# One merged first stage (conditioning vector, norm, pooling sums and the first head pair's projections), and an attention loop turned round by one stage

## The chip, the cores and the metric

The kernel runs on one core of a Trainium2 chip. The metric is the device time of one execution in microseconds, read as the median of several runs; lower is better.

## The reference

The kernel computes one layer on x of shape (1, 2048, 1024). Only its first half bears on this change:

```python
mods = silu(c) @ w_ada + b_ada        # shift1, scale1, gate1, shift2, scale2, gate2, 1024 each
h    = rms_norm(x, g1) * (1 + scale1) + shift1
proj = h @ w_in                       # q | k | v | p | gate_sb | gate_pool
o_sb   = stick_breaking_attention(q, k, v)             # 8 heads of 64
pooled = trailing_mean(p, windows 2, 4, 8, 16) - p     # 4 groups of 128 channels
o_pool = (pooled @ pool_w) * pool_scale
merged = sigmoid(gate_sb) * (o_sb @ w_branch_sb) + sigmoid(gate_pool) * (o_pool @ w_branch_pool)
x = x + gate1 * (merged @ w_out)
# then the mixture of experts with shift2, scale2, gate2, and a last norm
```

All arrays are float32. A large product is made of three fp32r products: each operand is split into a high part (a rounded copy) and a low part (operand minus high part), and high*high, high*low and low*high are summed.

## The kernel before, in words

The program is a chain of phases with a barrier of all engines between two of them. Inside a phase each engine runs its own list of instructions in order, and semaphores tie the lists together. No scheduler moves anything: the order is the order of the code.

1. `modulation_phase` ("ada"): 8 MB of `w_ada` come in four transfers, one for each 512 columns of shift1 and scale1. TensorE sums half of the 1024 rows of c and VectorE adds up the other half; the result, broadcast to 128 partitions, is `mod1`.
2. `front_phase` ("fr"): for 16 tiles of 128 tokens: square and root on ScalarE, h on VectorE (two passes over 128x1024), eight transposes on TensorE (`turn`), a copy to `hT` on ScalarE. For each chunk of 512 tokens (last chunk of the sequence first) eight pieces of `hT` (128 channels x 512 tokens) are split and multiplied into four sums, the four pooling groups: 12 matmuls per piece. The sliding means and their small product `map_group` follow one chunk behind. `hT` is also written to `hT_dram`.
3. `attention_phase` ("att"): a hardware loop `Fori(0, PAIRS)` over four head pairs. Its body is first the projections of the pair (pieces are read again from `hT_dram`, split again, and multiplied into q, k and v: 9 matmuls per piece, 32 pieces), then the attention of the pair: 40 steps of scores, sigmoid (ScalarE), a scan on VectorE (`prod`), transposes (`turn`) and the weighting with v (`weigh`). Pieces 0 to 2 of the next pair are prepared late in the attention of this one. The weights of pairs 1 to 3 are loaded and split by GpSimd (POOL); those of pair 0 by ScalarE and VectorE at the start of the phase.
4. `branches_phase` ("mix"), the output projection, the routing, the experts and the last norm. They are not changed but for the start of "mix".

The start of a row of shift2, scale2, gate1 and gate2 (`mod2`, `gate2`) is made in the front phase: GpSimd clears both, and SyncE loads the bias into partition 0. `branches_phase` then adds products to them.

Of the kernel before, what the change touches and what calls it, by code (L numbers as in the profile page):

```python
# [24 lines left out]
ds = bass.ds  # L25
# [93 lines left out]
def modulation_phase(nc, ins, const, mod1, c_act):  # L119


    N = 2 * D // BANK
    WIDE = KD // 2
    with ExitStack() as stack:
        s = Scope(nc, stack, "ada")
        part, summed = s.sb("part", [P, N, BANK]), s.sem("summed")
        w = s.sb("w", [P, N, KD, BANK])
        c_col, c_sig = s.sb("c_col", [P, KD]), s.sb("c_sig", [P, KD])
        c_wide = s.sb("c_wide", [P, WIDE, P])
        g = s.sb("g", [P, D])  # L130
        out = s.ps("out", [P, N, BANK])
        w_loaded = s.sems("w_loaded", N)
        c_loaded, b_loaded, g_loaded = s.sem("c_loaded"), s.sem("b_loaded"), s.sem("g_loaded")
        sig_done, act_done, wide_done = s.sem("sig_done"), s.sem("act_done"), s.sem("wide_done")
        product_done, added, scaled = s.sem("product_done"), s.sem("added"), s.sem("scaled")
        w_ada = ins["w_ada"][0].rearrange("(p k) n -> p k n", k=KD)
        block = stack.enter_context(nc.Block())

        @block.sync
        def _(sp):  # L140
            for n in range(N):
                sp.dma_start(w[:, n], w_ada[:, :, n * BANK:(n + 1) * BANK]).then_inc(w_loaded[n], 16)
            sp.dma_start(mod1[:], ins["b_ada"][0:1, 0:2 * D].partition_broadcast(P)).then_inc(b_loaded, 16)
            sp.dma_start(g[:], ins["norm1_g"][0:1].partition_broadcast(P)).then_inc(g_loaded, 16)

        @block.scalar
        def _(act):
            act.dma_start(c_col[:], ins["c"][0].rearrange("(p k) -> p k", k=KD)).then_inc(c_loaded, 16)
            act.wait_ge(c_loaded, 16)
            act.activation(c_sig[:], c_col[:], ACT.Sigmoid).then_inc(sig_done, 1)  # L150

        @block.tensor
        def _(pe):
            pe.wait_ge(wide_done, WIDE)
            for n in range(N):
                pe.wait_ge(w_loaded[n], 16)
                for k in range(WIDE):
                    pe.matmul(out[:, n], c_wide[:, k], w[:, n, k], start=(k == 0), stop=False)

                pe.wait_ge(summed, (n + 1) * (KD - WIDE))  # L160
                pe.matmul(out[:, n], const["ones"][:], part[:, n], start=False, stop=True).then_inc(product_done, 1)

        @block.vector
        def _(dve):
            dve.wait_ge(sig_done, 1)
            dve.tensor_tensor(c_act[:], c_col[:], c_sig[:], ALU.mult).then_inc(act_done, 1)
            dve.wait_ge(act_done, 1)
            for k in range(WIDE):
                dve.tensor_scalar(c_wide[:, k], const["ones"][:], c_act[:, k:k + 1], None, ALU.mult).then_inc(wide_done, 1)

            def add(n):
                if n == 0:
                    dve.wait_ge(b_loaded, 16)
                dve.wait_ge(product_done, n + 1)
                columns = mod1[:, n * BANK:(n + 1) * BANK]
                dve.tensor_tensor(columns, columns, out[:, n], ALU.add).then_inc(added, 1)

            for n in range(N):
                dve.wait_ge(w_loaded[n], 16)
                for k in range(WIDE, KD):  # L180
                    if k == WIDE:
                        dve.tensor_scalar(part[:, n], w[:, n, k], c_act[:, k:k + 1], None, ALU.mult).then_inc(summed, 1)
                    else:

                        dve.wait_ge(summed, n * (KD - WIDE) + k - WIDE)
                        dve.scalar_tensor_tensor(part[:, n], w[:, n, k], c_act[:, k:k + 1], part[:, n],
                                                 ALU.mult, ALU.add).then_inc(summed, 1)
            for n in range(N):
                add(n)
            dve.wait_ge(added, N)  # L190
            dve.wait_ge(g_loaded, 16)
            scale = mod1[:, D:2 * D]
            dve.scalar_tensor_tensor(scale, scale, 1.0, g[:], ALU.add, ALU.mult).then_inc(scaled, 1)
            dve.wait_ge(scaled, 1)


def front_phase(nc, ins, const, mod1, mod2, gate2, hT_dram, opT_dram, hT_stored):

    CHUNKS, TC = SEQ // BANK, BANK // P
    RING = 4
    L = BANK + PAD  # L210
    with ExitStack() as stack:
        s = Scope(nc, stack, "fr")
        PARTS = ("high", "low")
        x, h = s.sb("x", [P, 2, D]), s.sb("h", [P, 2, D])
        junk = s.sb("junk", [P, D])
        ssq, rms, rstd = s.sb("ssq", [P, 2]), s.sb("rms", [P, 2]), s.sb("rstd", [P, 2])
# [1816 lines left out]
```

## Time and profile before

| | before |
|---|---|
| median of 3 runs | 2762.98 us (2762.14 to 2766.31) |
| the profiled execution, own time | 2763.07 us |
| its span, first to last instruction | 2761.1 us |
| TensorE busy | 2449.2 us (89%) |
| VectorE busy | 1639.6 us (59%) |
| ScalarE busy | 1295.3 us (47%) |
| GpSimd busy | 452.3 us (16%) |
| mean granted TensorE clock | 0.936 of full speed |

Busy shares are averages over the whole program; the change touches its first 990 us. TensorE's matmuls are pipelined, so two of them overlap in the records, and what one costs is the distance between two starts. The granted clock stands at 1.0 for 2.4 GHz and at 0.5 for 1.2 GHz.

### The profile page before, as it was taken

The numbers are of one execution on the slowest core, as the hardware profiler recorded it, in microseconds if no ns is written. First come the engines' busy times: TensorE is split into PE (matmuls) and PEld (weight loads), VectorE is DVE, ScalarE is ACT, GpSimd is POOL, SyncE is SP. The second block draws the span as 40 slices with busy tenths as digits, with TensorE's granted clock in tenths as the row PEclk, the third lists the DMA queues.
The fourth block names the chain that finished last, engine by engine and source line by source line (L and its number), as shares of the span: only waits on it lengthen the run. The fifth ranks groups of instructions, "written<-read, shape, count | busy, mean of one in ns | idle before, by whom it ended". The sixth has DMA issues, their size and how long they took to land. (4 is left out here: it accounts for less than half of the span.)

```text
span 2761.1 us, 38288 instructions
## 1 busy us (share of the span) xinstructions
PE 2449.2 (89%) x11726; PEld 1876.0 (68%) x11727; DVE 1639.6 (59%) x1641; ACT 1295.3 (47%) x1839; POOL 452.3 (16%) x447
## 2 busy tenths in 40 slices
PE   4978999999999979999999799759999999999940
PEld 2757557556566558787878588748888888888830
DVE  5754764855846744545453444468567865568839
ACT  3523664754746732323232222217556755557724
POOL 1000200101000035343443011001101111111122
PEclk7989999999999989999999899869999999999975
DMA  7425114023031055554544444248678986579897
GB/s 252 156 85 144 39 31 116 20 60 91 5 91 44 13 190 175 174 186 148 187 151 126 151 157 157 97 172 328 255 285 308 401 326 237 225 286 401 345 356 324
DMA packets 233503, 503.43 MB, mean 182 GB/s; under 512 B 20162, under 2 KB 136898, under 8 KB 208707
## 3 DMA queue, kind: packets, MB, share of 16 engines
q1 hardware_dynamic: 190820, 365.39, 37.5%
q0 software_dynamic: 28384, 103.82, 11.0%
q10 hardware_dynamic: 14208, 33.04, 3.1%
q8 instruction: 53, 0.87, 0.1%
q14 instruction: 38, 0.31, 0.0%
HBM read 417.78 MB, written 84.41 MB: 182 GB/s over the span
## 5 line engine op out<-in xcount | busy, mean ns | idle before, releaser
L1652 DVE TENSOR_TENSOR moe_low<-moe_raw,moe_high 128x2048 fp32r<-128x2048 f32 x192 | 431.2, 2287 | 76.6 <-ACT moe_high L1753 76.6
L1753 ACT CAST moe_high<-moe_raw 128x2048 fp32r<-128x2048 f32 x192 | 357.3, 1911 | 51.9 <-issue 36.3
L860 DVE TENSOR_TENSOR_SCAN att_prod<-att_stay,att_prod,all_causal 128x512 f32<-128x512 f32 x192 | 241.5, 1311 | 43.9 <-ACT att_stay L760 43.6
L961 PE MATMUL mix_gate_ps<-mix_hT_high,mix_wg_high 128*128 128x512 f32 x512 | 201.3, 393 | 28.2 <-DVE mix_hT_low L1071 17.3
L672 PEld LDWEIGHTS att_turned<-all_ident,att_prod 128*128 128x128 f32 x1088 | 122.1, 146 | 127.8 <-DVE att_prod L860 101.1
L962 PE MATMUL mix_gate_ps<-mix_hT_low,mix_wg_high 128*128 128x512 f32 x512 | 200.2, 391 | 0.0
L963 PE MATMUL mix_gate_ps<-mix_hT_high,mix_wg_low 128*128 128x512 f32 x512 | 200.2, 391 | 0.0
L804 DVE TENSOR_TENSOR att_piece_low<-att_x,att_piece_high 128x512 fp32r<-128x512 f32 x131 | 90.2, 690 | 182.4 <-ACT att_piece_high L724 181.2
L769 ACT COPY att_prodT<-att_turned 128x512 f32<-128x512 f32 (+3 forms) x320 | 154.7, 532 | 80.9 <-PE att_turned L672 79.9
L1100 DVE TENSOR_TENSOR mix_gate<-mix_gate,mix_branch_ps 128x512 f32<-128x512 f32 x64 | 43.9, 686 | 242.9 <-PE mix_branch_ps L963 242.9
L672 PE MATMUL att_turned<-all_ident,att_prod 128*128 128x128 f32 x1088 | 165.9, 292 | 15.9 <-DVE att_prod L860 13.2
L760 ACT ACTIVATE att_stay<-att_z 128x512 f32<-128x512 f32 (+3 forms) x320 | 154.0, 536 | 35.7 <-PE att_z L660 35.0
L724 ACT CAST att_piece_high<-att_x 128x512 fp32r<-128x512 f32 x131 | 81.4, 623 | 158.5 <-PE att_z L636 95.9
L1687 PE MATMUL moe_gate<-moe_high,moe_hT_high 128*128 128x512 f32 x352 | 143.8, 409 | 8.2 <-DVE moe_low L1652 8.2
L685 PE MATMUL att_acc<-att_prodT,att_dv 128*64 128x512 f32 (+3 forms) x640 | 150.0, 556 | 0.0
L1056 ACT ACTIVATE mix_gate<-mix_gate_ps 128x512 f32<-128x512 f32 x64 | 38.3, 598 | 232.2 <-PE mix_gate_ps L963 232.2
L1687 PE MATMUL moe_up<-moe_high,moe_hT_high 128*128 128x512 f32 x352 | 143.1, 406 | 0.0
L1687 PE MATMUL moe_down<-moe_high,moe_act_hT_high 128*128 128x512 f32 x352 | 140.1, 398 | 2.8 <-DVE moe_act_hT_low L1845 2.8
L1688 PE MATMUL moe_gate<-moe_low,moe_hT_high 128*128 128x512 f32 x352 | 140.0, 398 | 0.0
L1689 PE MATMUL moe_gate<-moe_high,moe_hT_low 128*128 128x512 f32 x352 | 139.9, 397 | 0.0
L1688 PE MATMUL moe_down<-moe_low,moe_act_hT_high 128*128 128x512 f32 x352 | 139.8, 397 | 0.0
L1689 PE MATMUL moe_down<-moe_high,moe_act_hT_low 128*128 128x512 f32 x352 | 139.7, 397 | 0.0
(286 smaller groups left out, 5523.8 us busy)
## 6 DMA issues: line engine op xcount, KB each, us to landing
moe_raw<-in_w_exp_gate SPq DMA_DIRECT2D x64, 1024.0 KB, 7.2
moe_raw<-in_w_exp_up SPq DMA_DIRECT2D x64, 1024.0 KB, 8.7
moe_raw<-in_w_exp_down SPq DMA_DIRECT2D x64, 1024.0 KB, 7.8
att_x<-hT_rows SPq DMA_DIRECT2D x132, 256.0 KB, 3.2
mix_raw_g<-in_w_in SPq DMA_DIRECT2D x64, 512.0 KB, 4.0
y_rows<-moe_y ACTq DMA_DIRECT2D x44, 512.0 KB, 8.2
mix_raw_mod<-in_w_ada POOLq DMA_DIRECT2D x32, 512.0 KB, 5.3
y_rows<-moe_zero SPq DMA_DIRECT2D x21, 512.0 KB
```

The costliest lines, as they stand in the source:

```text
L672: mm = pe.transpose(turned[:, h, b * P:(b + 1) * P], prod[:, n % PROD_RING, h, b * P:(b + 1) * P], const["ident"][:])
L760: act.activation(stay[:, n % 2, h, 0:m * P], z[:, 2 * (n % 2) + h, 0:m * P], ACT.Sigmoid, scale=-HD ** -0.5).then_inc(stay_done, 1)
L769: act.copy(prodT[u % 2][:, h, lead:CHUNK, i * P:(i + 1) * P], turned[:, h, 0:m * P].rearrange("p (b t) -> p b t", t=P)).then_inc(prodT_don ...
L860: dve.tensor_tensor_scan(prod[:, n % PROD_RING, h, 0:m * P], stay[:, n % 2, h, 0:m * P], mask, start, ALU.mult, ALU.max).then_inc(prod_don ...
L961: pe.matmul(to, w[0][:, k], x[0][:, k], start=(k == 0), stop=False)
L962: pe.matmul(to, w[0][:, k], x[1][:, k], start=False, stop=False)
L963: mm = pe.matmul(to, w[1][:, k], x[0][:, k], start=False, stop=(k == blocks - 1))
L1652: eng.tensor_tensor(low[:, c], raw[:, c], high[:, c].bitcast(F32), ALU.subtract).then_inc(low_done[c], 1)
L1687: pe.matmul(to, x[0][:, k], w_high, start=(k == 0), stop=False)
L1688: pe.matmul(to, x[0][:, k], w_low, start=False, stop=False)
L1689: mm = pe.matmul(to, x[1][:, k], w_high, start=False, stop=(k == 2 * k_half - 1))
L1753: act.copy(high[:, c], raw[:, c]).then_inc(high_done[c], 1)
```

## The change

- `modulation_phase` is gone. Its work opens the new `front_phase`. `w_ada` comes in eight transfers, one for each row index k, and for each k four matmuls write four strips of 32 partitions of one PSUM bank (`proj[strip(j), 0]`, weights `c_wide` of 32 columns). Four transposes turn the result so that shift and scale are one number per partition (`mods`).
- x tiles are only scaled by 1/rms on VectorE (`scale_rows`), before the transposes; shift and scale are applied by one VectorE instruction per piece on the transposed PSUM tile (`make_piece`), which writes `hT`, a ring of two pieces. GpSimd stores each piece by itself.
- The stage has seven sums per chunk, four pooling groups and q, k, v of the first pair: 21 matmuls per piece. Each sum has one PSUM bank; the eighth bank (`scratch`) is shared by the transposes and the small product of the pooling.
- In `attention_phase` the projections of the first pair, their weight loads and their piece loads are gone. The loop is `Fori(0, PAIRS - 1)` with the attention of pair g first and the projections of pair g + 1 behind it; the attention of the last pair stands behind the loop.
- Clearing `mod2` and `gate2` and the two bias loads move to the start of `branches_phase`, ahead of the first loads there on SyncE and on GpSimd.

The core of the diff (the loop over k, the loop over n and `make_piece` stand in the lists of TensorE and VectorE; the last two pieces are of `branches_phase`):

```diff
-def modulation_phase(nc, ins, const, mod1, c_act):
+def front_phase(nc, ins, const, c_act, queries, keys, vT, hT_dram, opT_dram, hT_stored):
+    RING, AHEAD, H_RING, ADA_RING = 4, 3, len(hT_stored), 3
+            def load_ada(k):
+                if k >= ADA_RING:
+                    sp.wait_ge(ada_used, k - ADA_RING + 1)
+                sp.dma_start(w_ada[:, k % ADA_RING], ada_rows[:, k, 0:2 * D]).then_inc(ada_loaded[k % ADA_RING], 16)
+            def load_raw(b):
+                if b >= 2:
+                    sp.wait_ge(w_low, b - 1)
+            for k in range(KD):
+                pe.wait_ge(ada_loaded[k % ADA_RING], 16 * (k // ADA_RING + 1))
+                for j in range(N):
+                    mm = pe.matmul(proj[strip(j), 0], c_wide[:, k], w_ada[:, k % ADA_RING, j * BANK:(j + 1) * BANK],
+                                   start=(k == 0), stop=(k == KD - 1))
+            for n in range(PIECES):
+                if n + AHEAD < PIECES:
+                    turn(n + AHEAD)
+                project(n)
+            def make_piece(n):
+                dve.wait_ge(turn_done, n + 1)
+                if n >= H_RING:
+                    dve.wait_ge(hT_stored[n % H_RING], 16 * (n // H_RING))
+                dve.tensor_scalar(hT[:, n % H_RING], scratch[:], mods[:, 2 + k // 4, k % 4:k % 4 + 1],
+                                  mods[:, k // 4, k % 4:k % 4 + 1], ALU.mult, ALU.add).then_inc(h_done, 1)
+                dve.wait_ge(piece_high, n + 1)
+                low(piece[1][:, n % RING], hT[:, n % H_RING], piece[0][:, n % RING]).then_inc(piece_low, 1)
...
-            with pe.Fori(0, PAIRS) as g:
+            turn_dv(0, 0)
+            turn_dv(0, 1)
+            with pe.Fori(0, PAIRS - 1) as g:
+                attend(g)
+                projections(g + 1)
+            attend(PAIRS - 1)
...
         def _(sp):
+            sp.wait_ge(zeroed, 2)
+            sp.dma_start(mod2[0:1], ins["b_ada"][0:1, 2 * D:5 * D]).then_inc(b_loaded, 16)
+            sp.dma_start(gate2[0:1], ins["b_ada"][0:1, 5 * D:]).then_inc(b_loaded, 16)
...
+            pool.memset(mod2[:], 0.0).then_inc(zeroed, 1)
+            pool.memset(gate2[:], 0.0).then_inc(zeroed, 1)
+            pool.wait_ge(b_loaded, 32)
             with pool.Fori(0, NB) as b:
```

Where the loop's branch stands in TensorE's list is the first place that matters. Before, the end of the body is the last `weigh`, and behind the branch the body begins again with the projections (the first two blocks here, the end and the start of the body):

```order
L685 MATMUL att_acc<-att_prodT,att_dv 64x256 x2
L685 MATMUL att_acc<-att_prodT,att_dv 64x128 x2
L613 REGISTER_ALU
L613 COMPARE_AND_BRANCH
L517 UNCONDITIONAL_BRANCH
```

```order
L613 UNCONDITIONAL_BRANCH
L613 ISA
L633 ISA
L636 MATMUL att_z<-att_piece_high,att_w_high 128x512
L636 MATMUL att_z<-att_piece_low,att_w_high 128x512
```

Now the body ends with the projections (`turn_dv(1)` last), and the last attention follows the branch:

```order
L651 MATMUL att_turned<-att_piece_high,att_w_low 128x512
L631 REGISTER_ALU
L636 MATMUL att_acc<-all_ident,att_dvT 128x128 x4
L725 REGISTER_ALU
L725 COMPARE_AND_BRANCH
L675 MATMUL att_z<-qkv_k_high,qkv_q_high 128x512 x2
```

The branch has moved from the passage attention-to-projections to the passage projections-to-attention, and it is passed three times instead of four.

The second place is SyncE's queue at the program's start. Before (L142 to L144 load the modulation's data, L275 is x and L280 a column block of `w_in`):

```order
L142 DMA ada_w<-in_w_ada 128x8x512 x4
L143 DMA mod<-in_b_ada 128x2048
L144 DMA ada_g<-in_norm_g 128x1024
L124 UNCONDITIONAL_BRANCH
L268 UNCONDITIONAL_BRANCH [waits barrier_Pool_Activation_PE_DVE_SP_release]
L275 DMA fr_x<-in_x 128x1024
L280 DMA fr_raw<-in_w_in 128x8x128
```

Now, L194 is a row index of `w_ada`, L189 x, L199 a column block of `w_in`:

```order
L194 DMA fr_early<-in_w_ada 128x2048 x3
L189 DMA fr_x<-in_x 128x1024 x4
L199 DMA fr_raw<-in_w_in 128x8x128 x2
L194 DMA fr_early<-in_w_ada 128x2048 [waits fr_ada_used]
L199 DMA fr_raw<-in_w_in 128x8x128 [waits fr_w_low]
L194 DMA fr_early<-in_w_ada 128x2048 [waits fr_ada_used]
L199 DMA fr_raw<-in_w_in 128x8x128 [waits fr_w_low]
```

The pair of the last two lines comes five times in all; the loads of the modulation now stand in one queue with x and with the split of the weights.

## Rows read from the trace of the kernel before

**Rows 1.** Stages up to the first attention: length, busy time (count) by engine, PEclk, DMA
```profile
0.00:65.64 65.64, 29.75 (x81) 16.41 (x82) 34.31 (x48) 19.88 (x32) 7.81 (x35) 0.77 0.70 245
65.64:184.40 118.76, 110.92 (x494) 86.73 (x494) 77.71 (x114) 53.85 (x97) 2.69 (x3) 0.98 0.38 133
202.60:216.80 14.20, 0.00 (x1) 0.00 (x1) 4.39 (x6) 5.03 (x7) 0.00 (x0) 0.50 0.66 185
216.80:284.60 67.80, 67.80 (x294) 55.93 (x295) 25.92 (x39) 23.77 (x41) 0.89 (x1) 0.97 0.48 132
```

**Rows 2.** Timeline, program's start: start, duration, engine, line, instruction
```profile
13.49 0.49 DVE L182 TENSOR_SCALAR ada_part<-ada_w,all_c_act 128x512 f32<-128x512 f32 x1 [6.35 <-DMA ada_w<-in_w_ada]
...
28.92 0.49 DVE L182 TENSOR_SCALAR ada_part<-ada_w,all_c_act 128x512 f32<-128x512 f32 x1 [2.26 <-DMA ada_w<-in_w_ada]
...
65.64 0.76 PE L323 MATMUL fr_proj<-fr_piece_high,fr_w_high 128*128 128x512 f32 x1
```

**Rows 3.** DMA issues up to 240 us: count, size, microseconds to landing
```profile
fr_raw<-in_w_in SPq DMA_DIRECT2D x4, 512.0 KB, 4.7
```

**Rows 4.** Timeline of TensorE in the front phase: pitches
```profile
71.60 0.40 PE L323 MATMUL fr_proj<-fr_piece_high,fr_w_low 128*128 128x512 f32 x1
...
72.94 0.39 PE L323 MATMUL fr_proj<-fr_piece_low,fr_w_high 128*128 128x512 f32 x1
...
77.83 0.39 PE L323 MATMUL fr_proj<-fr_piece_low,fr_w_high 128*128 128x512 f32 x1
...
170.93 0.39 PE L323 MATMUL fr_proj<-fr_piece_high,fr_w_low 128*128 128x512 f32 x1
...
172.26 0.40 PE L323 MATMUL fr_proj<-fr_piece_low,fr_w_high 128*128 128x512 f32 x1
```

**Rows 5.** Timeline of TensorE in the attention: `weigh` in two column halves
```profile
395.64 1.08 PE L685 MATMUL att_acc<-att_prodT,att_dv 128*64 128x512 f32 x4
396.65 0.66 PE L672 MATMUL att_turned<-all_ident,att_prod 128*128 128x128 f32 x4
```

**Rows 6.** VectorE, groups by line, 36 to 203 us: busy, mean ns, idle before
```profile
L433 DVE TENSOR_TENSOR fr_piece_low<-fr_hT,fr_piece_high 128x512 fp32r<-128x512 f32 x32 | 20.7, 686 | 27.5 <-ACT fr_piece_high L378 27.5
```

**Rows 7.** Timeline, end of the front phase and start of attention
```profile
186.50 0.71 DVE L477 TENSOR_TENSOR fr_sums<-fr_pT 128x527 f32<-128x527 f32 x1 [7.05 <-ACT fr_pT L390]
...
202.60 0.06 DVE L834 MEMSET att_vT<- 128x1 f32 x1 [5.84 <-PEq L211]
...
216.80 0.80 PE L636 MATMUL att_z<-att_piece_high,att_w_high 128*128 128x512 f32 x1 [17.91 <-DVE att_piece_low L804]
```

**Rows 8.** Timeline, pair 0, from its projections to its attention
```profile
284.16 0.39 PE L636 MATMUL att_turned<-att_piece_high,att_w_low 128*128 128x512 f32 x1
...
286.66 1.28 ACT L760 ACT_TABLE_LOAD   x1
...
291.51 1.75 PE L672 MATMUL att_turned<-all_ident,att_prod 128*128 128x128 f32 x7 [0.75 <-ACT att_dv L739]
```

**Rows 9.** Timeline, the loop's branch between pairs (0 to 1, and 2 to 3)
```profile
405.19 1.28 ACT L724 ACT_TABLE_LOAD   x1 [2.15 <-issue]
406.70 0.58 PE L636 MATMUL att_z<-att_piece_high,att_w_high 128*128 128x512 f32 x1 [4.85 <-issue]
...
411.90 0.40 PE L636 MATMUL att_z<-att_piece_low,att_w_high 128*128 128x512 f32 x1
...
785.81 0.59 PE L636 MATMUL att_z<-att_piece_high,att_w_high 128*128 128x512 f32 x1 [4.67 <-issue]
```

**Rows 10.** Timeline of GpSimd in the front phase: clearing `mod2` and `gate2`
```profile
36.17 2.66 POOL L408 MEMSET mod<- 128x3072 f32 x1 [32.61 <-POOLq L124]
...
38.77 0.95 POOL L409 MEMSET all_gate<- 128x1024 f32 x1
```

**Rows 11.** Timeline, start of the mix phase
```profile
971.03 0.91 POOL L943 DMA_DIRECT2D mix_x<-hT_rows  x1 [284.87 <-DVEq L1108]
...
982.59 0.79 PE L961 MATMUL mix_gate_ps<-mix_hT_high,mix_wg_high 128*128 128x512 f32 x1 [17.29 <-DVE mix_hT_low L1071]
```

More of the change, by code:

```diff
@@ L116, in _ @@
             pool.wait_ge(floats, 1)
-def modulation_phase(nc, ins, const, mod1, c_act):
[L122 to L194, printed above, removed]
@@ L258, in behind, with strip @@
-        def behind(work):
-            return {"pool": lambda i, q: work(i, q - 2) if q >= 2 else None,
-                    "pool_end": lambda i: [work(i, g) for g in (GROUPS - 2, GROUPS - 1)]}
+        def strip(j):
+            return slice(j * STRIP, (j + 1) * STRIP)
         def tokens(i):
@@ new lines, in _ @@
+            for b in range(OUTS):
+                split(b)
+            for n in range(AHEAD):
+                high(n)
+            for n in range(PIECES):
+                i, k = n // KD, n % KD
+                if i and k == 0:
+                    take(i - 1)
+                if n + AHEAD < PIECES:
+                    high(n + AHEAD)
+                if i + 1 < CHUNKS and k < TC:
+                    square((i + 1) * TC + k)
+                if i and k % 2:
+                    finish(i - 1, k // 2)
@@ L562, in _ @@
         def _(pool):
+            pool.sem_inc(w_high, 3)
+            pool.sem_inc(w_low, 3)
             with pool.Fori(1, PAIRS) as g:
@@ L742, in _, with attend @@
             act.sem_inc(o_done, 1)
-            for j, off in enumerate((0, K_OFF, V_OFF)):
-                act.dma_start(raw0[j], w_in[:, :, off:off + P]).then_inc(w0_loaded[j], 16)
-            for j in range(3):
-                act.wait_ge(w0_loaded[j], 16)
-                act.copy(w[0][:, j], raw0[j]).then_inc(w_high, 1)
-            for n in range(RING):
-                split_piece(0, n)
-            with act.Fori(0, PAIRS) as g:
-                projections(act, g, split_piece, take)
+            act.sem_inc(high_done, 3 * CHUNKS)
+            act.sem_inc(piece_high, PIECES)
+            def attend(g, more):
                 def stays(n):
@@ L787, in _ @@
                 for n in range(N):
-                    if n in PIECES_AT:
+                    if more and n in PIECES_AT:
                         split_piece(g + 1, PIECES_AT.index(n))
@@ L799, in _ @@
                         finish(q)
+            for c in range(CHUNKS - 2):
+                copy_dv(0, c)
+            with act.Fori(0, PAIRS - 1) as g:
+                attend(g, True)
+                projections(act, g + 1, split_piece, take)
+            attend(PAIRS - 1, False)
         @block.vector
@@ L861, in _ @@
                                                ALU.mult, ALU.max).then_inc(prod_done, 1)
+            for c in range(CHUNKS - 1):
+                step_v(0, c)
+            with dve.Fori(0, PAIRS - 1) as g:
+                attend(g, True)
+                projections(dve, g + 1, split_piece, take)
+            attend(PAIRS - 1, False)
 def branches_phase(nc, ins, const, c_act, mod2, gate2, hT_dram, oT_dram, opT_dram, mT_dram):
```

431 lines of the change are left out of this document (248 added, 183 removed).

## The prediction

> **What bounds the kernel now.** I read the stages first, then the timeline at each passage that the change touches. In the stages [rows 1] the reader is to see that TensorE holds the stage of the four pooling sums (110.9 of 118.8 us busy) and the first pair's projections (67.8 of 67.8), while between them 14.2 us pass in which it does nothing, and that of the first 65.64 us it works 29.8. So two kinds of stretch cost time without matmuls: the start, and the passages between stages. A third kind is the passage between pairs [rows 9]: after the last `weigh` TensorE sits idle for 4.85 us (4.67 us at the third), waiting for nothing that the profile shows ("issue"), and ScalarE comes back 2.15 us after its last work, also from "issue". This is where the loop's branch stands. The passage from projections to attention of a pair [rows 8] has no branch, and ends 7.1 us after the last projection (284.4 to 291.51), held by copies, a table load and the first scans.
>
> **Prices.** A projection matmul costs (77.83 - 72.94) / 21 = 0.233 us; eight transposes cost 72.94 - 71.60 less two matmuls, 0.87 us, so four cost 0.44; a small product of the pooling costs 172.26 - 170.93 less two matmuls, 0.86 us [rows 4]. At the low clock, after an idle stretch, the 13 steps from 406.70 to 411.90 take 5.2 us, where 13 times 0.233 is 3.0: 2.2 us are lost [rows 9].
>
> **(a) The start.** Between 13.49 and 28.92 three transfers of 2 MB arrive, 5.14 us each [rows 2], so 1 MB takes 2.57 us, and the stream, seen from its waiting engine, begins at 13.49 - 5.14 = 8.35. In the new order the last row index of `w_ada` has ahead of it, on SyncE's queue, the 8 MB of `w_ada` (20.6 us with itself), four x tiles of 512 KB (5.1 us) and six blocks of `w_in`. Such a block lands 4.7 us after its issue when few are under way [rows 3]; in a stream it costs no less than an x tile (1.3 us) and no more than that 4.7. I take 2.3, half the landing time, since most of a landing is not transfer. The splits that release the next blocks (1.0 us on ScalarE, then 1.2 on VectorE) keep ahead of such a stream. The last index is then there at 8.35 + 20.6 + 5.1 + 13.8 = 47.8 (41.8 to 62.2 by the two bounds).
>
> The four strip matmuls for it: in the attention two matmuls of 64 columns each, side by side, take 396.65 - 395.64 = 1.01 us [rows 5], barely more than the 0.86 of one full-width float32 product [rows 4]. So halves run side by side, and I take 1 us for four strips, 2 us at the low clock. If four did not overlap, it would be four times 1.7 us at that clock. The Trainium skill, "TensorEngine Tiling (Array Packing)", Key Properties, says that different tiles execute weight loads and matmuls in parallel, and gives four tiles for 128x32. By it the eight indices cost some 8 to 16 us in all, hidden under the stream; the trace agrees for two halves.
>
> Then, one after another: three VectorE passes (0.69 each, 2.1), four transposes cold (1.0) and a small copy (0.4), four transposes of piece 0 (0.9), apply (0.69), ScalarE's high part (0.6), low part (0.69 [rows 6]), the seventh weight split (1.2), piece 1 (apply and the wait for ScalarE and low part, 2.1), apply for piece 2 (0.7, its ring slot being free by then), and TensorE's transposes of piece 3 (0.9), ahead of the first product. That is 2.0 + 11.8 = 13.8 us, so the first product starts at 61.6 against 65.64: **-4.0** (bounds -10 to +10; with strips that don't overlap up to 10 more).
>
> **(b) The merged stage.** 32 pieces x 21 matmuls x 0.233 = 156.6; 29 times four transposes, 12.8; 12 small products inside the stage, 10.3; three changes of chunk, where each of the seven banks must be copied out first; ScalarE's first copy takes 0.5 us, after which its pace (0.5) is faster than TensorE's (3 x 0.233), and the first small product then waits a little for VectorE: 1.2 each, 3.6; the low clock at the start 2.2. Sum 185.5. Before, the two stages took 118.76 + 67.80 = 186.56 [rows 1]: **-1.1**. The number of matmuls is the same, 384 + 288 = 672; what is saved in stalls is spent on the smaller groups. Bounds: -7 (no stalls) to +15 (0.5 us more on each piece).
>
> VectorE covers this: per chunk eight pieces at 2.1 us with the wait for ScalarE, four scalings at 1.2 (twice the 0.49 of a 512-wide one [rows 2] and a reciprocal), q and k low with their waits 4, the sliding means 14 passes of 0.7 (9.8): 36 of the 46.4 us that TensorE needs. If this cover goes, the surplus counts four times.
>
> **(c) The tail.** The means of the last chunk now start behind seven copies and two more splits on VectorE instead of four copies: 4.5 us after the last product instead of 2.1 [rows 7]. The rest is the same chain of mean, product, scale and store, 18.2 us before: **+2.4**.
>
> **(d) The first pair's own stage start** [rows 1, 7]: from the attention's first instruction at 202.60 to its first matmul at 216.80, loads and splits of weights and of pieces. It is gone: **-14.2** (no bound below: the work is not there any more).
>
> **(e) Entry into the attention.** The last 6.9 us (284.60 to 291.51) become a block entry with three value differences, their transposes and copies, then the same scores, table load, sigmoid, scan: 8.4 us by these durations, **+1.5** (0 to +6, the upper end being one stall as in [rows 9]).
>
> **(f) The loop's branch.** Three passages from attention to projections lose it: 4.8 us idle and 2.2 at the low clock, 7.0 each, **-21**. Pieces 0 to 2 are ready there, so TensorE goes straight on. In the new place it is taken twice. There TensorE returns at 285.0 + 4.85 = 289.8, scores at the low clock end at 291.1, and the sigmoid that could start at 287.94 (end of the table load [rows 8]) starts 3.2 later; the following transposes are slower too: 3.5 each, **+7** for two. Bounds for one: 0, hidden in the 7.1 us of that passage, and 7.0, the old price. The third time the branch falls through; I take nothing, and keep 3.5 for the range. The Trainium skill, "Runtime: NRT & Kernel Launch", Instruction fetch mechanics, says that a taken branch whose target is outside the fetched window waits for a fetch. By it the last passage is free and the sum as above; without it, it would be 3.5 us more.
>
> **(g) The start of the mix phase.** GpSimd now clears first, 2.66 + 0.95 = 3.6 us [rows 10], SyncE waits for it, issues two small loads (0.6) that land about 2 us later, and only then does GpSimd issue the load of x, on which the first matmul waits (971.03 to 982.59 [rows 11]). Nothing covers it: **+6** (+4 to +8). SyncE's weight blocks are 4.2 late, but are needed later than x.
>
> **Sum.** -4.0 - 1.1 + 2.4 - 14.2 + 1.5 - 21 + 7 + 6 = -23.4. The profiled execution took 2763.07 us, with a span of 2761.1, and the median is 2762.98, so no correction is needed: 2739.7. About 0.2% (5.5 us) is what a measurement of this kernel can tell from no change.
>
> **The rivals.**
> - *The branch costs in its new place what it did in the old* (three times 7.0, or the start lands at its late bound). For it: nothing in [rows 8] shows how three engines come back together. Against: they have 7.1 us of other waits there. (f) becomes 0 and the time 2754.
> - *More than forecast.* The branch hides in the passage, the blocks of `w_in` stream like x: -7 and -6, the time 2727. For it: that passage waits on ScalarE, which lost only 2.15.
> - *Slower: VectorE's ordered list becomes the bound of the merged stage.* In `make_piece` it stops for ScalarE's high part, and ScalarE itself stops in `finish` for a product that waits for VectorE's means. With 2 us more per piece its chunk grows from 36 to 52 us, about the point where the gain is used up (46.4 + 23.4 / 4 = 52.3); with 3 us more it is 60, and 4 x 13.6 = 54 us are lost: 2794. Against: before, VectorE was busy 77.7 of 118.8 us in a similar list [rows 1], and there are three pieces in hand.
> - *No change to speak of.* The branch at its old price and a late start together: 2758 to 2764.
>
> **How the numbers follow.** The forecast 0.57, the branch's full price 0.14, more than forecast 0.15, no change 0.07, slower 0.07. The first three are faster: 0.86. Range: from 2720 (below the second rival) to 2760; it leaves out most of the last two and a little below. The likeliest single value is 2740.
>
> **What would show it.** First product of the merged stage near 62 and its last near 247; piece period near 5.8 us with no VectorE wait above 1 us inside a chunk; the first transposes of the scans near 277 instead of 291.5; no "issue" idle between attention and projections, two such idles between projections and attention, and a passage there of some 10.5 us; the mix phase's first matmul 17 to 18 us after the phase's end instead of 11.6 after GpSimd's load. I am wrong if the first product starts after 70, if TensorE waits for pieces in mid chunk, or if the new passage costs over 14 us.

## The result, and the profile after

The changed kernel takes **2730.8 us** (median of 4 runs, 2728.2 to 2732.3) against 2763.0, a ratio of 0.9879 (95% interval 0.9866 to 0.9891): 32 us faster, where 23 were forecast (2740, range 2720 to 2760). Its profiled execution took 2732.34 us, 30.7 less than that of before.

First the stages of the changed kernel (length, busy time and count by engine, PEclk, DMA share, GB/s), which answer to [rows 1]: the start, the merged stage, and what lies between its last product and the first transposes of the scans.

```profile
0.00:59.84 59.84, 20.45 (x84) 5.35 (x86) 19.52 (x35) 17.20 (x26) 5.13 (x35) 1.00 0.84 291
59.84:245.04 185.20, 182.25 (x810) 142.70 (x808) 87.76 (x139) 53.09 (x101) 15.73 (x30) 1.00 0.22 83
245.04:273.25 28.21, 14.27 (x36) 6.79 (x37) 16.19 (x24) 11.66 (x22) 1.61 (x2) 0.58 0.28 94
```

In the merged stage TensorE is busy for 182.25 of 185.20 us, and VectorE for less than half of it. What TensorE waited for there (us in total, times, longest) is short:

```profile
PE fr_scratch L289 <- DVE fr_hT L427: 1.1, 1, 1.1
PE fr_proj L276 <- ACT fr_early L338: 1.0, 3, 0.3
PE fr_scratch L289 <- issue: 0.7, 1, 0.7
```

The borders of these stretches in the timeline: the strips of the last row index, the first and the last product, the last pooling product, the block's entry, the first transposes of the scans.

```profile
45.94 1.94 PE L296 MATMUL fr_proj<-fr_early,fr_c_wide 128*32 128x512 f32 x8 [2.27 <-DMA fr_early<-in_w_ada]
...
59.84 0.78 PE L276 MATMUL fr_proj<-fr_piece_high,fr_w_high 128*128 128x512 f32 x1
...
62.97 0.63 PE L276 MATMUL fr_proj<-fr_piece_low,fr_w_high 128*128 128x512 f32 x1
63.40 0.54 PE L276 MATMUL fr_proj<-fr_piece_high,fr_w_low 128*128 128x512 f32 x1
...
64.01 0.40 PE L276 MATMUL fr_proj<-fr_piece_low,fr_w_high 128*128 128x512 f32 x1
64.24 0.39 PE L276 MATMUL fr_proj<-fr_piece_high,fr_w_low 128*128 128x512 f32 x1
...
244.48 0.39 PE L276 MATMUL fr_proj<-fr_piece_high,fr_w_low 128*128 128x512 f32 x1
250.17 2.08 PE L289 MATMUL fr_scratch<-fr_mean,fr_w 128*128 128x512 f32 x2 [5.30 <-DVE fr_mean L464]
...
266.32 1.94 PE L636 MATMUL att_acc<-all_ident,att_dvT 128*128 128x128 f32 x8 [4.86 <-DVE att_dvT L854]
...
273.25 1.09 PE L687 MATMUL att_turned<-all_ident,att_prod 128*128 128x128 f32 x8 [0.88 <-DVE att_prod L880]
```

The granted clock of 1.00 in the row of the start does not fit these matmuls: they start 0.43 us apart up to 63.40 and 0.23 apart from 64.01 on, so TensorE came out of the start at 1.2 GHz.

Now the loop. The first row is the passage from attention to projections (no idle time is put down ahead of it), the others the passage from projections to attention, with the branch.

```profile
384.48 0.50 PE L651 MATMUL att_z<-att_piece_high,att_w_high 128*128 128x512 f32 x1
...
450.16 0.39 PE L651 MATMUL att_turned<-att_piece_high,att_w_low 128*128 128x512 f32 x1
...
452.67 0.50 PE L675 MATMUL att_z<-qkv_k_high,qkv_q_high 64*128 64x512 f32 x2 [1.68 <-DVE qkv_k_low L827]
...
453.77 1.28 ACT L776 ACT_TABLE_LOAD   x1 [1.13 <-issue]
```

The reader is to see that the 4.85 us of idle time in [rows 9] have no counterpart on either side: at the branch TensorE waits 1.68 us, and for VectorE. The start of the mix phase, to be set beside [rows 10, 11]:

```profile
932.30 2.66 POOL L971 MEMSET mod<- 128x3072 f32 x1 [273.95 <-POOLq L77]
934.89 0.95 POOL L972 MEMSET all_gate<- 128x1024 f32 x1
935.87 0.31 SPq L933 DMA_DIRECT2D mod<-in_b_ada  x1
...
938.83 0.91 POOL L977 DMA_DIRECT2D mix_x<-hT_rows  x1 [2.99 <-DMA all_gate<-in_b_ada]
...
951.60 0.79 PE L995 MATMUL mix_gate_ps<-mix_hT_high,mix_wg_high 128*128 128x512 f32 x1 [24.05 <-DVE mix_hT_low L1105]
```

The last `weigh` group, which closes the loop's account, starts here in the changed kernel and, second, in the kernel before:

```profile
924.31 3.23 PE L700 MATMUL att_acc<-att_prodT,att_dv 128*64 128x512 f32 x20
```

```profile
962.06 3.23 PE L685 MATMUL att_acc<-att_prodT,att_dv 128*64 128x512 f32 x20
```

The whole account, by differences of such starts in the two timelines:

| term | forecast | measured | from |
|---|---|---|---|
| (a) start | -4.0 | -5.8 | first product 59.84, was 65.64 |
| (b) merged stage | -1.1 | -1.4 | 185.2, was 186.56 |
| (c) tail | +2.4 | +1.9 | 245.04 to 265.17, was 18.2 |
| (d) pair 0's own start | -14.2 | -14.2 | gone |
| (e) entry | +1.5 | +1.2 | 265.17 to 273.25, was 6.9 |
| (f) the loop | -14 | -19.5 | first transposes of the scans to last `weigh` group: 651.06, was 670.55 |
| (g) mix start | +6 | +6.8 | last `weigh` group to first mix matmul: 27.29, was 20.53 |
| sum | -23.4 | -31.0 | own times: -30.7 |

The loop's -19.5, where a passage runs from the start of the last `weigh` group of a pair (or of its last projection) to the next stage's first matmul (or first transposes): the three passages from attention to projections fell from 8.1 to 3.2 us (-14.7), the projections behind them from 67.5 on average, first matmul to start of the last, to 65.7 (-5.5, TensorE keeping 2.4 GHz), the passages into attention of pairs 1 to 3 went from 7.07, 7.34 and 6.85 to 7.96, 7.84 and 5.37 (-0.1), the attention itself +0.8.

### The profile page after: what moved, and what is told of

It reads as the page before. It is cut to its first block and busy times, and to the rows that moved or that the text cites. A ratio compares the mean times of both kernels' runs of the same rounds, so it can differ in the third digit from the quotient of the medians.

```text
span 2730.3 us, 37852 instructions
## 1 busy us (share of the span) xinstructions
PE 2432.4 (89%) x11754; PEld 1856.1 (68%) x11755; DVE 1610.9 (59%) x1609; ACT 1254.7 (46%) x1783; POOL 471.8 (17%) x475
## 5 line engine op out<-in xcount | busy, mean ns | idle before, releaser
L1693 POOL COPY moe_row<-all_slot_rows 128x1 uint32 (+1 forms) x45 | 22.3, 496 | 715.1 <-PE moe_turned L1736 632.1
L827 DVE TENSOR_TENSOR att_piece_low<-att_x,att_piece_high 128x512 fp32r<-128x512 f32 x96 | 66.3, 690 | 124.6 <-ACT att_piece_high L746 124.2
```

## Experiments

Each was timed in 5 rounds beside the kernel before, which came to 2762.1 (runs 1, 2, 9, 10), 2762.6 (3, 4, 8, 11) and 2760.9 (5 to 7), so differences between runs of different groups are uncertain by one or two microseconds. Two questions were open: what the branch costs and why, and how far the other terms reach.

**1. The loop branches where it did; all else as in the changed kernel.**

```diff
-            with pe.Fori(0, PAIRS - 1) as g:
-                attend(g)
-                projections(g + 1)
-            attend(PAIRS - 1)
+            attend(0)
+            with pe.Fori(1, PAIRS) as g:
+                projections(g)
+                attend(g)
```

and the same on ScalarE and VectorE.

> The changed kernel with the attention loop of TensorE, ScalarE and VectorE turned back: the first attention stands ahead, and the loop's body is projections, then attention. All else stays merged. If the place of the branch is what gave the 19.5 us that the trace shows behind the first scans, two taken branches are back between attention and projections, 7 us each (4.9 idle, 2 at the low clock), the entry of the loop costs something between 0 and 7, and two passages to the attention get 0.7 back while the last loses 1.5: 13 to 21 us slower than the changed kernel, 2744 to 2752. Rival: the gain came from the missing first projections and the entry, and the place is worth little: within 4 us of the changed kernel's 2730.8.

Measured: 2731.7 (2728.8 to 2735.9), ratio 0.9891 (0.9877 to 0.9905), no different from the changed kernel. The theory on which term (f) stood, that a branch at this place costs 7 us, falls. The first passage with a taken branch, in this variant:

```profile
569.88 0.49 PE L651 MATMUL att_z<-att_piece_high,att_w_high 128*128 128x512 f32 x1 [1.30 <-issue]
```

It has 1.30 us of idle time (the second 1.17) and matmuls at full clock, where the same code in the kernel before had 4.85 and matmuls of 0.63 us.

**2. No loop: attention and projections of the pairs written out on the three engines.**

```diff
-            with pe.Fori(0, PAIRS - 1) as g:
+            for g in range(PAIRS - 1):
```

> The changed kernel with no loop on TensorE, ScalarE and VectorE in the attention phase: four attentions and three projections written out. If a taken branch in the new place costs what the two passages of 7.9 us have more than the branchless third (5.4 us), 5 us are saved: 2726. If the idle time lies in the fetch of code that is not in the engine's memory, branch or no branch, the passages stay: 2731. If longer straight code itself starves an engine, slower than 2731.

Measured: 2730.0 (2726.7 to 2730.8), ratio 0.9880 (0.9865 to 0.9895). The first passage into attention:

```profile
450.17 0.39 PE L651 MATMUL att_turned<-att_piece_high,att_w_low 128*128 128x512 f32 x1
...
457.18 1.97 PE L687 MATMUL att_turned<-all_ident,att_prod 128*128 128x128 f32 x8 [0.68 <-ACT att_dv L761]
```

The first two are 7.01 and 6.77 us, against 7.96 and 7.84 with the branch: at its new place a taken branch, of the three engines together, costs 1.0 us, not the 3.5 forecast. The third passage, which has no taken branch in either, takes 5.37 in both.

**3. The kernel before, with SyncE's loads moved away from the branch.** What else stands at the branch of the kernel before? SyncE issues three loads of hidden-state blocks at 404.08, which the changed kernel issues earlier:

```profile
404.08 2.11 SPq L585 DMA_DIRECT2D att_x<-hT_rows  x3
```

They were moved ahead there too:

```diff
+                store_o(g, 0)
+                for n in range(X_RING, X_RING + RING):
+                    load_x(g + 1, n)
-                for q in range(CHUNKS):
+                for q in range(1, CHUNKS):
                     store_o(g, q)
```

> The kernel before, changed in SyncE's list alone: the three loads of hidden-state blocks that stood behind the last output store of a pair (they leave at 404.08, just as TensorE and ScalarE branch back) stand behind the pair's first store, as in the changed kernel; their first instances leave ahead of the loop. Nothing else is moved, and the loops of the three engines are as before. Theory (the fetch of the branched-to instructions goes through the same 16 DMA engines and stood behind these loads): the passage from attention to projections falls from 8.1 to about 4.5 us, as in the run with the branch at its old place, and TensorE keeps its high clock, so the next projections take 65.7 and not 67.8: 3 x 3.6 plus 3 x 2.1 is 17, so about 2746 (2742 to 2750). Rival (the branch costs what it costs in this program, whatever SyncE does; what shortened it in the changed kernel is the place of the code): 2763, within 3.

**4. The reverse, on the variant of run 1.**

```diff
-                store_o(g, 0)
+                for q in range(CHUNKS):
+                    store_o(g, q)
                 for n in range(X_RING, X_RING + RING):
                     load_x(g + 1, n)
-                for q in range(1, CHUNKS):
-                    store_o(g, q)
```

> The reverse of the run before, on the variant of the changed kernel whose loop branches between attention and projections (2731.7 us): SyncE's three loads stand behind the last store of the pair again. Theory (loads in the way of the fetch): each of the two passages with a taken branch grows from 4.4 to about 8 us and the projections behind it run at the low clock for a while, 2 x (3.6 + 2.1) = 11, so about 2743 (2739 to 2747); the first passage, which enters the loop with no branch, stays near 3.2. Rival (the place of the code): 2732, within 3.

Measured: 2762.0 (ratio 1.0001, 0.9990 to 1.0011) and 2729.6 (0.9878, 0.9863 to 0.9893). Neither moved. The idle time stayed where it was, in run 3 and in run 4:

```profile
405.43 0.45 PE L641 MATMUL att_z<-att_piece_high,att_w_high 128*128 128x512 f32 x1 [4.83 <-issue]
```

```profile
571.59 0.49 PE L650 MATMUL att_z<-att_piece_high,att_w_high 128*128 128x512 f32 x1 [1.48 <-issue]
```

The theory of transfers in the way falls on both sides. What it led to were the rows of the instruction fetches. In the whole trace of the kernel before (packets, MB, share), queue 8 moved

```profile
q8 instruction: 53, 0.87, 0.1%
```

that is 53 fetches of 16.4 KB. An instruction of the compiled list takes 64 bytes (5374 of them in 343,936 bytes), so a fetch brings 256. Run 2, which has no loop here, bears it out and shows that queue 8 is TensorE's: from 281.6 to 923.9 us TensorE's records hold 7408 instructions and the queue 29 fetches, 255 for each. Near the branch, TensorE's weight load and matmul in the kernel before:

```profile
403.43 0.19 PEld L636 LDWEIGHTS att_z<-att_piece_high,att_w_high 128*128 128x128 f32 x1 [1.83 <-issue]
...
406.70 0.58 PE L636 MATMUL att_z<-att_piece_high,att_w_high 128*128 128x512 f32 x1 [4.85 <-issue]
```

The weight load is there 1.6 us after the last `weigh` (1.3 in run 1); its own matmul comes 3.27 us later. In that kernel one fetch starts at 400.37 and one at 403.94, each 1.41 us long; in run 1 one at 567.00 and one at 570.38. Set against the end of the pair's last `weigh` (401.85; 568.58), the first fetch starts 1.5 to 1.6 us ahead of it and the second 1.8 to 2.1 behind it, in both kernels: the fetches are the same. (The first has landed before SyncE's loads leave at 404.08; the second is under way then, but runs 3 and 4 have shown that the loads are of no account.) What differs is which instruction is in which: in the kernel before, the weight load starts 3.1 us behind the start of the first fetch and the matmul 2.8 behind that of the second; in run 1 both start 2.9 behind that of the first. So the reading is that the fetched block ends, in the kernel before, between the loop's first weight load and its matmul. Runs 5 to 7 put it to the test.

**5. The kernel before, with eight more instructions.**

```diff
             pe.sem_inc(piece_used, RING)
+            for _ in range(8):
+                pe.sem_inc(spare, 1)
             pe.wait_ge(v_pad, 1)
```

> The kernel before with eight more instructions in TensorE's list just ahead of the attention loop (eight increments of a semaphore that nobody waits for), and nothing else. What the traces show: in the kernel before, one 16 KB instruction fetch on queue 8 lands 1.6 us ahead of the end of the last product of a pair and one 1.9 us behind it; the first weight load of the next pair starts 3.2 us behind the first of them, and its matmul 2.95 us behind the second. In the variant with the branch at its old place the fetches land at the same distances, and the first weight load and the first matmul both start 3.1 us behind the first. Theory (the block of instructions that is fetched at the branch ends, in this program, just behind the loop's first weight load, so that its matmul waits for a second fetch): eight instructions more move the loop's head wholly behind that border. The passage from attention to projections falls from 8.1 to about 4.5 us, TensorE keeps 2.4 GHz, and the projections take 65.7 and not 67.5: 3 x 3.6 plus 3 x 1.8 is 16, so about 2747 (2743 to 2750). Rival (the branch costs 4.9 us in this kernel for another reason, as ScalarE's table load at the loop's top or what other engines do there): 2763, within 3. The Trainium skill, page Runtime: NRT & Kernel Launch, section Instruction fetch mechanics, says that instructions come in blocks of 16 KiB, that prefetch is sequential and that a taken branch breaks it.

(Where this says that a fetch lands, the records show its start.) Measured: **2747.6** (2745.3 to 2751.4) against 2760.9 for the kernel before in the same rounds, ratio 0.9950 (0.9936 to 0.9963). Eight instructions that do nothing take 13 us off. The branch in this run:

```profile
403.87 0.19 PEld L639 LDWEIGHTS att_z<-att_piece_high,att_w_high 128*128 128x128 f32 x1 [1.48 <-issue]
403.87 0.49 PE L639 MATMUL att_z<-att_piece_high,att_w_high 128*128 128x512 f32 x1 [1.24 <-issue]
```

The three idle times are 1.24, 1.53 and 1.20 (were 4.85, 4.97, 4.67), the passages 4.5 on average, and the projections 66.06 each from first matmul to the end of the last (were 68.2, 67.4, 68.1): 10.5 + 5.5 = 16 us, as expected. Other stretches, where nothing was changed, differ too between the two profiled executions: 2.9 us were lost in the front phase (its last pooling product starts at 199.69, was 196.82) and 4.6 up to the first transposes of the scans, and the attention of the first pair took 3.8 less, as it did in run 3. That is not explained.

**6. The reverse: run 1 with 195 more instructions at the start of TensorE's list.** The loop's first weight load is number 1239 in the kernel before and 3339 in run 1: 2100 apart, eight blocks and 52. So in run 1 it stands 52 behind a border, and 204 more would bring the next border to it.

> The reverse: the variant of the changed kernel with the branch at its old place (2731.7 us), with 195 more instructions of the same kind at the very start of TensorE's list, where TensorE waits for data until 45 us. Counted in the compiled programs, they bring the loop's head to the place in a block of 256 instructions that it has in the kernel before, or up to nine short of it. Theory: in the two passages with a taken branch the projections stand still for 2.6 to 3.6 us at one of their first five matmuls, and TensorE runs at 1.2 GHz for a stretch behind it: 2 x (2.6 to 3.6) plus 2 x 1.8, so about 2740 (2736 to 2743), and the first passage, which has no taken branch, stays at 3.2. Rival (where the head lies in a block is of no account): 2732, within 3.

Measured: 2751.8 (2747.6 to 2752.8), 20 us over run 1, more than both theories said.

```profile
583.62 0.39 PE L654 MATMUL att_z<-att_piece_low,att_w_high 128*128 128x512 f32 x1
...
586.62 0.59 PE L654 MATMUL att_z<-att_piece_high,att_w_low 128*128 128x512 f32 x1 [2.61 <-issue]
587.01 0.63 PE L654 MATMUL att_z<-att_piece_high,att_w_high 128*128 128x512 f32 x1
```

The stall of 2.61 us is there, at the third matmul, with 0.63 us matmuls behind it. In the second taken branch it stands at the third matmul again, but TensorE keeps 2.4 GHz there (the next matmul starts 0.23 us later):

```profile
775.10 0.40 PE L654 MATMUL att_z<-att_piece_high,att_w_low 128*128 128x512 f32 x1 [2.06 <-issue]
775.33 0.40 PE L654 MATMUL att_z<-att_piece_high,att_w_high 128*128 128x512 f32 x1
```

The projections take 71.6 and 68.3 us against 66.1. Of the 20 us, 11.9 are the price of the 195 instructions themselves: TensorE's first strips started at 34.27 instead of 10.97, and the first transposes of a piece at 63.79 instead of 51.87. By the end of the first pair's attention the run is 13.6 behind, at the start of the last `weigh` group 19.6: the part that belongs to the two branches is those 6.1 us, by the theory 2 x (2.6 + 1.8) = 8.8. That TensorE waits for data up to 45 us was no cover for a late start, since each strip's row index holds one of three slots.

**7. The changed kernel with 110 more.** This puts the head of its own loop, now the attention's first scores, at a border.

> The changed kernel itself, with 110 more such instructions at the start of TensorE's list: the head of its loop, which is now the attention's first scores, comes to within three instructions of the end of a block. In the changed kernel the first scores of a pair start 1.7 us behind the last projection, and ScalarE, which has a table load of 1.28 us there, reaches its first sigmoid 2.4 us behind them. Theory: the scores start about 4.9 us behind the last projection in the two passages with a taken branch; ScalarE's table load covers about 1 us of the 3.2, so the passage grows from 7.9 to between 9.4 and 11.1: about 2735 (2733 to 2739), close to the limit of what can be measured, and plain in the trace. That is the price that the prediction gave the branch at its new place. Rival: 2731, the passage 7.9 as before.

Measured: 2740.5 (2735.9 to 2742.7), ratio 0.9921 (0.9907 to 0.9935). ScalarE's table load and TensorE's first scores:

```profile
455.32 1.28 ACT L779 ACT_TABLE_LOAD   x1 [1.16 <-issue]
...
457.93 0.79 PE L678 MATMUL att_z<-qkv_k_high,qkv_q_high 64*128 64x512 f32 x2 [5.43 <-issue]
```

The two idle times are 5.43 and 4.94 us, and the passages 11.1 and 11.0 instead of 7.96 and 7.84. Here the weight load waits with its matmul: all that TensorE does between the two fetches is one register instruction, at 454.49. This is what the prediction described for the changed kernel ("two such idles", "a passage of some 10.5"); the changed kernel just does not have its loop's head there. With 1.5 us lost at the start, the profiled execution is 5.0 longer (2737.3 against 2732.3); the median is 9.7 longer, over the range that was expected; the five executions lie between 2735.9 and 2742.7, so the median does not tell more than that the kernel is slower.

**8. VectorE's room in the merged stage.** Three idle passes more per piece:

```diff
+                for _ in range(3):
+                    chained(dve.tensor_tensor(spare[:], hT[:, n % H_RING], hT[:, n % H_RING], ALU.add))
```

> The changed kernel with three more VectorE passes over 128x512 behind each rounding remainder of the merged stage, into a tile that nobody reads (32 pieces, 96 passes). Per chunk of 46.3 us VectorE's list is then about 33 + 24 x 0.69 = 50 us. If VectorE's list becomes the bound of the stage, 4 x 4 us and some 2 to 5 at its start: about 2750 (2744 to 2758). If the stage has more room than its rows say, within 4 of 2731.

Measured: 2744.6 (2742.2 to 2747.1), ratio 0.9933 (0.9919 to 0.9946): +13.8. The merged stage of this run:

```profile
64.21:260.20 195.99, 184.77 (x810) 142.34 (x808) 147.26 (x229) 52.91 (x100) 15.68 (x30) 0.99 0.21 78
```

Its first product is 4.4 later and the stage 10.8 longer, with 59.5 us more VectorE work in it: 14.9 us more per chunk, of which 2.7 show. In the changed kernel VectorE's list in the stage is 87.8 us of work and 45 of waits for ScalarE, 33 per chunk of 46.3, which leaves 13; the passes bring it to some 50, and the chunk takes 49.0. The slower rival of the prediction named the right resource; its point (52 us per chunk) was not reached.

**9. The clearing of the bias tables taken out of GpSimd's and SyncE's way** (VectorE clears and ScalarE's queue loads, ahead of their first work there; GpSimd waits only ahead of the sums that need the tables).

```diff
-            pool.memset(mod2[:], 0.0).then_inc(zeroed, 1)
-            pool.memset(gate2[:], 0.0).then_inc(zeroed, 1)
-            pool.wait_ge(b_loaded, 32)
...
+            dve.memset(mod2[:], 0.0).then_inc(zeroed, 1)
+            dve.memset(gate2[:], 0.0).then_inc(zeroed, 1)
```

> The changed kernel with the clearing of mod2 and gate2 at the start of the mix phase on VectorE, the two bias loads on ScalarE's queue, and GpSimd's wait for them only ahead of its own sums. If the clearing stands whole on the path there, the 6.8 us of the mix start come back: 2724, with the first product of the phase some 20.5 us after the last weigh group's start, as before the change. Rival: the load of x is held by the other loads anyway, and less than 2 us come back: 2729 to 2731.

Measured: 2722.5 (2721.7 to 2723.2), ratio 0.9856 (0.9841 to 0.9871): 8.3 better than the changed kernel. The last `weigh` group, the load of x and the first matmul:

```profile
922.55 3.23 PE L700 MATMUL att_acc<-att_prodT,att_dv 128*64 128x512 f32 x20
...
931.37 0.91 POOL L971 DMA_DIRECT2D mix_x<-hT_rows  x1 [270.48 <-DVEq L1140]
...
943.09 0.79 PE L990 MATMUL mix_gate_ps<-mix_hT_high,mix_wg_high 128*128 128x512 f32 x1 [17.30 <-DVE mix_hT_low L1103]
```

The load leaves 7.5 us earlier and the matmul starts 8.5 earlier, but 1.8 of both were gained ahead of the phase. From the last `weigh` group to the matmul it is 20.54 us, as in the kernel before (20.53): term (g), 6.8 us, is back whole.

**10. The eight row indices of `w_ada` ahead of all blocks of `w_in`,** the splits of the weights among the first pieces, and three slots for the blocks instead of two.

```diff
-            for b in range(2):
-                load_raw(b)
             for k in range(ADA_RING, KD):
                 load_ada(k)
-                load_raw(k - ADA_RING + 2)
+            for b in range(OUTS):
+                load_raw(b)
```

> The changed kernel with all eight transfers of w_ada ahead of the blocks of w_in on SyncE's queue, a ring of three raw blocks instead of two, and the splits of the weights on ScalarE and VectorE between and behind the first three pieces. If the start is held by the one queue, shift and scale are ready 12 us earlier, the first product starts near 48 instead of 59.8 and then waits for its weight blocks, whose last comes about when it did: the first piece ends near 58 instead of 66.4, 8 us gained: 2723 (2720 to 2728). Rival: the splits on ScalarE and VectorE become the bound and nothing is gained: 2731.

Measured: 2726.5 (2722.5 to 2728.0), ratio 0.9867 (0.9851 to 0.9882): 4.4 better. First product and a later one of this run:

```profile
48.70 0.78 PE L276 MATMUL fr_proj<-fr_piece_high,fr_w_high 128*128 128x512 f32 x1
...
57.91 0.50 PE L276 MATMUL fr_proj<-fr_piece_high,fr_w_high 128*128 128x512 f32 x1 [2.73 <-DVE fr_w_low L410]
...
241.51 0.39 PE L276 MATMUL fr_proj<-fr_piece_high,fr_w_low 128*128 128x512 f32 x1
```

The first product comes 11.1 us earlier, the last only 3.0: what arrives late now are the weights, and TensorE waits 4.9 us for their low parts. The 8 us that were expected did not come.

**11. Runs 9 and 10 together.**

> The changed kernel with both edits that gained by themselves: the bias tables of the later modulation zeroed by VectorE and loaded from ScalarE's queue during the first phase (2722.5 by itself, -8.3) and the modulation weights issued ahead of the input projection's at the start (2726.5 by itself, -4.4). The two lie at the two ends of the program: they add, so about 2718 (2715 to 2721). Rival (one of them gave its gain back to the other through ScalarE's or SyncE's queue): 2722 or more.

(As in run 9, the tables are cleared and loaded at the start of the mix phase.) Measured: **2719.3** (2717.9 to 2721.1), ratio 0.9843 (0.9829 to 0.9856): 43.7 us under the kernel before and 11.5 under the changed one; the two gains add (8.3 + 4.4 = 12.7) within a microsecond or so.

## Why the prediction was right, and where it was not

- **The time** lay in the range and the sign was right. The likeliest value was 9 us too high, and most of that is one term, (f).
- **(a)** Near, and right in its mechanism: an index's four strips took 1.94 us at the slow pace, which is the 2 us that was put down for strips side by side (at the high pace they took 1.06, in run 6), and the last index was at 45.94 where 47.8 was worked out: the six blocks of `w_in` cost 2.0 us each on average and not 2.3. They are not alike: the last indices follow one another by 4.2 us, 2.57 of which are the index, so the three blocks between them cost 1.7 each, while the one ahead of them took 3.4. The chain behind the strips took 12.0 us. The sum has 11.8, but its terms add up to 11.3, and the term should have read -4.5.
- **(b), (c), (e)** were right within 0.5 us each. TensorE's waits in the merged stage came to 2.8 us, the three changes of chunk to 1.0 of them, where the sum had 3.6.
- **(d)** is exact because nothing stands in its place.
- **(g)** was right (+6.8), and run 9 shows that it was all GpSimd's clearing and the two small loads, on the path.
- **(f) is the term that failed**: "In the new place it is taken twice ... 3.5 each, +7 for two". Measured: +2 for the branch itself (run 2), and -0.1 for the three passages together, since the third fell from 6.9 to 5.4, in every variant of the changed kernel with a loop or without (why, was not examined). The step that failed lies before it: the reading of [rows 9], that 4.85 us are what a branch costs. Runs 5 to 7 show that 1.1 to 1.5 is what it costs, and some 3.5 more only where the fetched block ends at the loop's first instructions. Run 7 brings back the forecast's passage in the changed kernel, and run 5 takes it out of the kernel before. Of the signs that were named, "two such idles" and "a passage there of some 10.5 us" are those that did not come.
- **The other half of (f) was luck.** The -21 at the old place was met (14.7 in the passages and 5.5 in the projections, 20.2), but not for the reason given: run 1, with the branch at the old place, takes the same time. In the changed kernel the loop's head is instruction 1892 of TensorE's list, 111 ahead of a border, where it was 1237, three ahead of one; that was nobody's aim, and a list 110 instructions longer puts it on a border again (run 7).
- **The rule that was weighed** decided nothing but the last passage, where it was right: with no taken branch it has no such idle time (5.37 us). The Trainium skill, "Runtime: NRT & Kernel Launch", Instruction fetch mechanics, says that instructions come in blocks of 16 KiB, that prefetch is sequential, and that a taken branch whose target is outside the fetched window waits for a fetch. The traces agree on the size: 53 fetches make 0.87 MB. The rule was used for whether a branch is taken alone; how many instructions of the loop lie in the first block behind the target was not asked.
- **The rivals.** "More than forecast" (2727) is nearest to what was measured: the branch all but hides, as it said, while the blocks of `w_in` gave 1.8 us and not 6. "The branch costs in its new place what it did in the old" is refuted by run 2. VectorE's list did not bind; run 8 shows where it would.

One reading of the whole result follows from run 5: some 13 of the 32 us could be had from the kernel before with eight idle instructions. Turned round or not, the loop costs the same (run 1 against the changed kernel: 0.8 us between the medians, 0.9891 against 0.9879, not to be told from nothing). What the change itself brings, beside the kernel before with its head moved, is 2747.6 to 2730.8, 17 us between the medians and 20 by the two ratios (0.9950 and 0.9879), and most of that is pair 0's own start (d).

## What to carry to other kernels

An idle time put down to "issue" behind a loop's branch is not a fixed price: look whether one or a few instructions of the loop's head start microseconds before the rest (a weight load before its own matmul in the kernel before, one register instruction in run 7), and at the instruction fetches near them; a handful of idle instructions ahead of the loop may take it away, and any edit further up may bring it back. So compare two versions of a kernel with that in mind before a gain is credited to the edit. And what the next phase waits for first, here a load behind a clearing of tables, costs its full length, for nothing hides it.

## What the runs showed of the hardware

- A taken branch of TensorE from attention to projections cost 1.1 to 1.5 us of idle time where the head of the loop lay whole in the block that is fetched for it (runs 1, 4 and 5). Where the block ended within the loop's first instructions it was 4.5 to 5.0 (the kernel before, run 3; 4.9 and 5.4 at the branch into the attention, run 7), or 1.1 to 1.2 and another 2.1 to 2.6 at the third matmul (run 6). In the kernel before TensorE then ran at 1.2 GHz for a stretch, which cost 1.8 us per pair; behind the stall of 2.06 us in run 6 it kept 2.4 GHz.
- Instructions start 2.3 to 3.1 us behind the start of the fetch that brings them (3.1 and 2.8 in the kernel before, 2.9 in run 1, 2.7 in run 5, 2.6 and 2.3 in run 6, 2.8 in run 7); the fetch itself takes 0.9 to 1.7 of that.
- The borders found lie ahead of instructions 1240 (kernel before), 3539 (run 6) and 2003 (run 7) of the compiled lists, counted from 0. Divided by 256 these leave 216, 211 and 211: blocks of 256, and five instructions of difference between the programs that were not pursued.
- An increment of a semaphore that nobody waits for is not free in numbers: TensorE came to its first matmul at 34.3 us behind 195 of them and at 21.1 behind 110, so 85 more cost 13.15 us, 0.15 us each; in run 6's trace they start 0.15 us apart.
